# VectorE instead of GpSimd forms the block sums of the weights in the first two Strassen units of each MLP

**Profiler page.** The page is one execution under the profiler, slowest core; times in us unless marked ns, Lnnn a source line. Parts: engine busy times, 40 slices in busy tenths (PEclk is TensorE's granted clock), DMA queues, the critical chain, the costliest instruction groups (busy, mean ns, idle before and its releaser), DMA issues.

```text
span 2453.2 us, 28316 instructions
## 1 busy us (share of the span) xinstructions
PE 2309.0 (94%) x10601; PEld 1898.4 (77%) x10601; DVE 1657.0 (68%) x1956; ACT 888.9 (36%) x1471; POOL 921.8 (38%) x356
## 2 busy tenths in 40 slices
PE   7999997999999999998998999987999999999998
PEld 5788885777788888887777777765777788888887
DVE  7544436579939669398466666676579839669396
ACT  4131122235334243344144444444135334243345
POOL 5424336443323233231644444446442323233230
PEclk9999998999999999999999999998999999999999
DMA  6111111345271542700522222212345171442701
GB/s 175 43 35 34 43 34 52 120 154 206 69 268 58 189 172 69 269 23 34 147 58 55 52 59 60 59 36 68 112 154 206 69 274 54 187 172 69 274 1 69
DMA packets 128832, 262.61 MB, mean 107 GB/s; under 512 B 7217, under 2 KB 81122, under 8 KB 121314
## 3 DMA queue, kind: packets, MB, share of 16 engines
q1 hardware_dynamic: 122658, 243.34, 28.5%
q10 hardware_dynamic: 6080, 17.96, 3.0%
HBM read 202.56 MB, written 41.94 MB: 100 GB/s over the span
## 4 chain that ended last, share of the span: by engine, by line
PE 77%; DVE 12%; issue 3%; ACT 3%; DMA 2%; ACTq 1%; POOL 1%; DVEq 0%; SPq 0%; POOLq 0%
PE aps L865 9%; PE aps L869 9%; PE aps L867 9%; PE dps L765 5%; PE dps L767 5%; PE dps L766 5%; PE dps L869 3%; PE mps L869 3%; PE mps L865 3%; PE dps L865 3%; PE dps L867 3%; PE mps L867 3%; PE dps L747 2%; PE dps L749 2%; PE dps L748 2%
## 5 line engine op out<-in xcount | busy, mean ns | idle before, releaser
L618 POOL TENSOR_TENSOR w_hi<-w_raw,ones 128x1024 fp32r<-128x1024 f32 x64 | 164.9, 2577 | 520.2 <-PE dps L767 290.2
L765 PE MATMUL dps<-one_hi,w_hi 128*128 128x512 f32 x608 | 260.6, 429 | 12.1 <-DVE a_next L1583 12.1
L865 PE MATMUL aps<-b_ring,w_hi 128*128 128x512 f32 x640 | 252.6, 395 | 13.8 <-issue 13.8
L867 PE MATMUL aps<-b_ring,w_lo 128*128 128x512 f32 x640 | 251.7, 393 | 0.0
L869 PE MATMUL aps<-b_ring,w_hi 128*128 128x512 f32 x640 | 251.7, 393 | 0.0
L703 POOL TENSOR_TENSOR s_blk<-s_blk,a 128x1024 f32<-128x1024 f32 x32 | 93.6, 2926 | 409.0 <-DVE w_lo L1627 283.1
L767 PE MATMUL dps<-one_lo,w_hi 128*128 128x512 f32 x608 | 242.4, 399 | 0.0
L766 PE MATMUL dps<-one_hi,w_lo 128*128 128x512 f32 x608 | 241.6, 397 | 0.0
L1645 DVE TENSOR_TENSOR b_ring<-h,b_ring 128x1024 fp32r<-128x1024 f32 x120 | 222.3, 1861 | 7.5 <-ACT b_ring L1248 7.5
L622 POOL TENSOR_TENSOR w_lo<-w_raw,w_hi 128x1024 fp32r<-128x1024 f32 x64 | 160.1, 2501 | 5.0
L747 PE MATMUL dps<-one_hi,w_hi 128*128 128x512 f32 x384 | 153.4, 399 | 6.9 <-DVE m_next L1583 3.6
(11 more groups left out here) (292 smaller groups left out, 5619.1 us busy)
## 6 DMA issues: line engine op xcount, KB each, us to landing
b_ring<-xs SPq DMA_DIRECT2D x42, 2048.0 KB, 7.9
xs<-b_ring SPq DMA_DIRECT2D x14, 2048.0 KB, 7.4
a<-in_w_up SPq DMA_DIRECT2D x16, 1024.0 KB, 5.3
a<-in_w_down SPq DMA_DIRECT2D x16, 1024.0 KB, 7.5
w_raw<-in_mlstm_w_in SPq DMA_DIRECT2D x24, 512.0 KB, 4.0
w_raw<-in_diff_w_in SPq DMA_DIRECT2D x24, 512.0 KB, 3.8
hspill<-h SPq DMA_DIRECT2D x2, 4096.0 KB, 13.3
h<-hspill SPq DMA_DIRECT2D x16, 512.0 KB, 3.6
```

The costliest lines, as they stand in the source:

```text
L618: nc.gpsimd.tensor_tensor(w_hi[:, slot], w_raw[:, slot], ones[:, :].unsqueeze(1).broadcast_to([P, NT, P]), ALU.mult).then_inc(pool_chain, 1)
L765: nc.tensor.matmul(dps[:, half], w_hi[:, slot, k], rh, start=(k == 0), stop=False)
L865: nc.tensor.matmul(to[:, n], wh, ring[:, 0, k], start=new and k == 0, stop=False, skip_group_check=not new)
L867: nc.tensor.matmul(to[:, n], wl, ring[:, 0, k], start=False, stop=False, skip_group_check=not new)
```

**Starting point.**

| what | value |
|---|---|
| median time, three runs | 2455.27 us |
| span of the profiled execution | 2453.2 us |
| TensorE busy | 2309.0 us, 94% |
| VectorE busy | 1657.0 us, 68% |
| ScalarE busy | 888.9 us, 36% |
| GpSimd busy | 921.8 us, 38% |
| GpSimd sums s2 (line 703, 32 of them in 16 units) | min 2.389, median 3.315, max 3.464 us |
| VectorE weight rests from `s_blk` (line 1627, 68 of them into `w_lo`) | min 1.206, median 1.223, max 3.408 us |
| matmuls in 20 us from 532, 552, 592, 612, 632 us (first MLP) | 61, 84, 71, 90, 69 |
| matmuls in 20 us from 1872, 1892, 1912, 1932 us (second MLP) | 78, 89, 59, 88 |

**Task.**

```python
def sq_relu_mlp(u, w_up, w_down):
    return jnp.square(jax.nn.relu(u @ w_up)) @ w_down
...
    for i in range(DEPTH):
        ...
        h = h + mix
        h = h + sq_relu_mlp(rmsnorm(h, ln_mlp[i]), w_up[i], w_down[i])
    return rmsnorm(h, ln_f)
```

**Modification.** For units 0 and 1 of each MLP, GpSimd's `a_sums` is left out, and the same eight sums per unit are issued by VectorE at fixed places at the end of its half stages (`SUMS_UP` in unit 0, `SUMS_DOWN` in unit 1). The semaphore `a_added`, which ScalarE and SyncE wait on, is now raised by VectorE for these units. Units 2 to 7 stay on GpSimd.

```diff
@@ GpSimd, a_sums
-                if unit == 0:
-                    pool.wait_ge(rstd_ready, 2 * layer + 2)
-                elif unit == 1:
-                    pool.wait_ge(b_ready, b_at(layer, 1, 0, 1))
                 for q in range(2):
-                    if unit > 0:
-                        pool.wait_ge(a_ready, half_stage(layer, unit - 1, 4 if up else 5, q))
+                    pool.wait_ge(a_ready, half_stage(layer, unit - 1, 4 if up else 5, q))
...
             def mlp(layer):
-                for unit in range(UNITS):
+                for unit in range(2, UNITS):
                     a_sums(layer, unit)
@@ VectorE
+            def early_sum(layer, unit, which, q):
+                up = unit % 2 == 0
+                a22, a12 = ("a22u", "a12u") if up else ("a22d", "a12d")
+                s1_at, s2_at = (2, 3) if up else (1, 2)
+                if which == "s1":
+                    dve.wait_ge(raw_ld["a21"], loaded_at(layer, unit))
+                    dve.wait_ge(raw_ld[a22], loaded_at_own(layer, unit // 2))
+                    if unit == 1:
+                        dve.wait_ge(a_ready, half_stage(layer, 0, 5, q))
+                    last = nc.vector.tensor_tensor(half_of(s_blk, q), half_of(a21, q), half_of(RAW[a22], q), ALU.add)
+                elif which == "s3":
+                    dve.wait_ge(raw_ld["a11"], loaded_at(layer, unit))
+                    dve.wait_ge(a_added, added_at(layer, unit, "s1", q))
+                    last = nc.vector.tensor_tensor(half_of(a21, q), half_of(a11, q), half_of(a21, q), ALU.subtract)
+                elif which == "s2":
+                    dve.wait_ge(a_ready, half_stage(layer, unit, s1_at, q))
+                    last = nc.vector.tensor_tensor(half_of(s_blk, q), half_of(s_blk, q), half_of(a11, q), ALU.subtract)
+                else:
+                    dve.wait_ge(raw_ld[a12], loaded_at_own(layer, unit // 2))
+                    dve.wait_ge(a_ready, half_stage(layer, unit, s2_at, q))
+                    last = nc.vector.tensor_tensor(half_of(s_blk, q), half_of(RAW[a12], q), half_of(s_blk, q), ALU.subtract)
+                last.then_inc(a_added, 1)
+
+            SUMS_UP = {(0, 1): [(0, "s1", 0), (0, "s1", 1)], (1, 0): [(0, "s3", 0), (0, "s3", 1)], (1, 1): [(0, "s2", 0)],
+                       (2, 0): [(0, "s2", 1)], (3, 0): [(0, "s4", 0)], (3, 1): [(0, "s4", 1)],
+                       (5, 1): [(1, "s1", 0)], (6, 0): [(1, "s1", 1), (1, "s3", 0)], (6, 1): [(1, "s3", 1)]}
+            SUMS_DOWN = {(0, 0): [(1, "s2", 0)], (0, 1): [(1, "s2", 1)], (1, 1): [(1, "s4", 0)], (2, 0): [(1, "s4", 1)]}
@@ up(layer, c), at the end of half stage (s, q)
                             first_unit(layer, s, q)
+                            for of, which, part in SUMS_UP.get((s, q), []):
+                                early_sum(layer, of, which, part)
@@ down(layer, c), after a_rest of half stage (s, q)
+                        if c == 0:
+                            for of, which, part in SUMS_DOWN.get((s, q), []):
+                                early_sum(layer, of, which, part)
```

**Predicted.** TensorE bounds the kernel, except in units 0 and 1 of each MLP, where VectorE runs late. Gains of about 4, 4 and 4.7 us make 12 to 13 per MLP, 25 in all, less a little: 2431 us (2421 to 2444, 8 in 10).

**Outcome.** Faster: a run takes 1.0% less time than it did.

The kernel after the change takes 2431.39 us (median of four runs, 2425.97 to 2433.57), against 2455.98 us before it (four runs). The ratio is 0.9898, with a 95% interval of 0.9886 to 0.991: faster by about 24.6 us, or 1.0%. The span of the profiled execution is 2430.1 us (before 2453.2 us), so the traces, which hold one execution each, show 23.1 us of it.

A forecast was written before the change was run, and what follows sets the result against it.

The forecast's parts named there:

- The cause: Units 0 and 1 of each MLP: GpSimd's sums make VectorE late, stretching about fourteen instructions by 2.1 us, some 30 us.
- What VectorE loses and gains: Each MLP: some 30 us of stretches removed, sixteen sums at about 1.13 us (18 us) added, VectorE has 12 us less.
- Unit 0: Each MLP's unit 0: 13 us of stretches go, 6.8 us of sums and a 1.5 us wait come; TensorE gains about 4.
- Unit 1: Each MLP's unit 1: both TensorE stops and the low clock after them should go, about 4 and 4.7 us.
- Nothing given back: Behind units 0 and 1 TensorE is the limit, so the 12 to 13 us per MLP, 25 us in all, stay.
- The way to the other side: VectorE's fixed order: sums plus ScalarE round trips cost 42 us for 30 saved, about 2470 us; chance of slower 0.06.

**Why the prediction was right.**

The forecast was 2431 us, and 2431.39 us was measured, against 2455.98 us before the change. The mechanism was as forecast, and so was the way that it reaches the end; the sizes were off by a microsecond or two in places, and the step that nothing would be given back did not quite hold. That the number fits to 0.4 us is luck: the four runs after the change lie 7.6 us apart.

**The cause.** VectorE and GpSimd get in each other's way, and VectorE sets the pace of the first two units of each MLP. GpSimd needs 2.39 us for a sum of 128 x 1024 when it is alone. While it runs, one VectorE instruction that reads two tiles from SBUF takes about 3.4 us where it takes 1.22 alone, that is up to 2.2 us of waiting; over the sixteen sums that moved in each MLP it was 30 us, 1.9 us per sum. With the same sum on VectorE the price is 1.13 us from start to start, so the sums are cheaper for VectorE than GpSimd's help was. The number that shows it: with all sums left on VectorE, 32 useless additions on GpSimd (7/8 of the size) took the kernel from 2431.4 to 2474.7 us, slower than before the change. With fills in their place, which read no tile and keep GpSimd busy for 54 us (the additions alone would be 32 x 1.68 = 54 us, and took 77), it took 2432.2 us. So neither the moment at which the sums are ready nor a busy GpSimd explains the gain; its reads do.

The Trainium skill says this in "SBUF — State Buffer", section "Who interferes with whom": a VectorE instruction with two SBUF inputs contends with a GpSimd instruction that reads SBUF, and not with one that only writes it. Both halves are confirmed here: an instruction of VectorE that takes 1.22 us alone took 2.70 us beside the additions and 1.22 us beside the fills. The Trainium skill's "GPSIMD Engine Reference", section "4.1 Engine selection", puts GpSimd at about twice VectorE's time for two-input work; the traces agree, 2.39 against 1.22 us.

**What VectorE loses and gains.** The forecast had 30 us of stretches removed per MLP, from fourteen instructions, and 18 us of sums added, so 12 us less. In the traces, instruction by instruction, fifteen are shorter in each MLP, by 30 us together. One at the end of unit 1 is nearly 2 us longer, since it now meets a sum of unit 2 on GpSimd, so 28 us are net. The sums have 1.22 us each, and 1.13 us between starts, 18 us. So VectorE has 10 us less to do per MLP, and the kernel gained 12 to 13. The difference is TensorE's clock: in the first MLP its waits fell from 9.5 to 2.3 us, and the other 5.9 us of 13.1 are matmuls that no longer run at the lower clock that stood behind the waits. That VectorE's time is what counts in these units was first read from the chain of waits; it was shown by giving it one more addition of 1.01 us behind each sum, without GpSimd: of 32 us added, 26 us arrived at the end (2457.6 us), and the whole gain was gone.

**Unit 0.** The forecast was 4 us: thirteen us of stretches go, 6.8 us of sums come, and one new wait of about 1.5 us for ScalarE stands behind the second half of the sum s2. The wait is there, 1.13 us long. TensorE restarts at 554.08 us, not 558.98 us; less the 0.07 us by which this execution was ahead at the start of the MLP, that is 4.8 us.

**Unit 1.** The forecast was that both standstills (2.39 and 2.83 us) and the lower clock behind them go, for 8.7 us. They went: the profile after has no wait of that kind there, and the windows of 20 us from 592 us on hold 88, 88 and 90 matmuls, of 90. TensorE's lead grew by 8.2 us over this unit, to 13.1 us. With only unit 0's sums moved, the kernel took 2447.2 us, 7.3 us less than before, 3.6 us per MLP. So about 30% of the gain comes with unit 0 alone, and 70% needs unit 1.

**Nothing given back.** This step was not quite right. TensorE is fully busy in the units behind, and the 13 us stay there, but of 13.1 us behind the first two units only 10.3 us were left when the second MLP began; some 2.8 us went in the attention stage between, in that one pair of executions. In the four kernels of the experiments the distance to the kernel before moves by 0.1 to 1.1 us over the same stretch, and within it by up to 2.4 us and in part back (with the fills from 10.8 to 8.4 and to 9.7 us). Whether this is a cost of the change or the scatter of single executions stays open. The second MLP's own gain (23.1 less 10.3, so 12.8 us) was as forecast. The two traces end 23.1 us apart, the medians lie 24.6 us apart, and the forecast was 24 us.

**The way to the other side.** The fear was that each sum costs VectorE a round trip through ScalarE as well, 42 us per MLP for 30 saved, and about 2470 us (12 us more per MLP would be 2479 us, if all of it arrived). In the first MLP only one such wait reached the path (1.13 us); two more, 1.74 and 1.94 us, fell where VectorE had idle time before as well (0.74 and 3.08 us) and TensorE had work.

**What to carry to other kernels.**

Work given to GpSimd is not free for VectorE: read what a VectorE instruction costs beside GpSimd and alone, and where VectorE is on the path, let it do the work itself if its own price (1.13 us here) is below what GpSimd's help costs (up to 2.2 us for one sum here). The mean of a group hides this; the minimum and maximum, or the instructions one by one beside GpSimd's, show it. In a stretch where TensorE runs without a wait beside the same sums on GpSimd, as in unit 2 of both kernels, I expect nothing to win by moving them; no run here tried it.

**What the runs showed of the hardware.**

How long VectorE is held up follows the GpSimd instruction. A GpSimd sum that takes 2.39 us alone draws a VectorE instruction of 1.22 us out by 2.2 us; the useless addition, 1.68 us alone, draws it out by 1.48 us. Each time VectorE loses about 0.2 us less than GpSimd's instruction lasts alone. GpSimd's instruction is drawn out too, from 2.39 to about 3.3 us and from 1.68 to about 2.6 us. A VectorE instruction that reads PSUM and not two tiles kept its 1.21 us beside the sums (the copy of the norm, at 534.77 us before the change).

The same standstill can be followed by a lower clock or not. In the kernel after, in the one with fills and in the one with unit 0 alone, TensorE waits 2.3 us near 551 us for VectorE. In the kernel after, in the first MLP, the next 5 us had a granted clock of 1.00; beside GpSimd's fills they had 0.66. Windows of the kernel after, and then of the kernel with fills:

```profile
550.00:555.00 5.00, 2.73 (x12) 1.94 (x12) 3.87 (x5) 4.43 (x5) 0.00 (x0) 1.00 0.63 216
555.00:560.00 5.00, 5.00 (x24) 4.13 (x23) 3.76 (x4) 1.89 (x3) 0.00 (x0) 1.00 0.97 413
```

```profile
550.00:555.00 5.00, 2.70 (x12) 1.93 (x12) 3.87 (x5) 3.74 (x4) 1.30 (x2) 1.00 0.55 159
555.00:560.00 5.00, 5.00 (x16) 3.95 (x16) 4.45 (x5) 1.07 (x2) 0.39 (x1) 0.66 1.08 454
```

TensorE had done nearly the same before, 23 and 22 matmuls in the 5 us ahead of these windows and 12 in the first of them, and got 24 or 16 in the next; 8 matmuls at 0.22 us are 1.8 us. In the second MLP of the kernel after, the same wait was followed by 16 matmuls at a clock of 0.66 (1830 to 1835 us). So a standstill of 2.3 us costs 2.3 or 4.1 us, and that may be part of the scatter of 7.6 us among the runs after the change.
